# Hybrid decoder step on one core: the loop over seven experts as a run-time loop instead of straight-line code

### Which function is being tuned?

```python
def swiglu(x, w_gu, w_down):
    F = w_down.shape[-2]
    gu = x @ w_gu
    return (jax.nn.silu(gu[..., :F]) * gu[..., F:]) @ w_down

def moe_swiglu(x, w_router, w_gu, w_down):
    logits = jnp.einsum('btd,de->bte', x, w_router).astype(jnp.float32)
    top_val, top_idx = lax.top_k(logits, TOP_K)
    gates = jax.nn.softmax(top_val, axis=-1)
    combine = jnp.einsum('btk,btke->bte', gates,
                         jax.nn.one_hot(top_idx, N_EXP, dtype=jnp.float32)).astype(x.dtype)
    y = jnp.zeros_like(x)
    for e in range(N_EXP):
        y = y + combine[..., e:e + 1] * swiglu(x, w_gu[e], w_down[e])
    return y
```

### What was edited?

On each of the four engines the Python loop over the first seven experts becomes a loop that the engine runs itself. The loop variable `e` is then a register, and so is each wait's total and each expert's address in HBM that is worked out from it. The body of one expert, the order of the work in it, the tiles and the buffers are as before.

```diff
@@ sync
-            for e in range(NE - 1):
+            with sp.Fori(0, NE - 1) as e:
                 for off in range(AHEAD, UNITS + AHEAD):
                     if off == 2 * AHEAD:
                         store_y(e, e + 1)
@@ scalar
-            for e in range(NE - 1):
+            with act.Fori(0, NE - 1) as e:
                 for off in range(2, UNITS + 2):
                     after_unit(e, off)
                     unit_hi(e, off + SPLITS)
@@ vector
-            for e in range(NE - 1):
+            with dve.Fori(0, NE - 1) as e:
                 for off in range(2, UNITS + 2):
                     after_expert_unit(e, off)
                     unit_lo(e, off + SPLITS)
@@ tensor
-            for e in range(NE - 1):
+            with pe.Fori(0, NE - 1) as e:
                 for u in range(2, TURN):
                     expert_unit(e, u, e + 1)
                     if u == ORDER.index(("up", NG - 1, 1)):
```

### Where does the old version spend its time?

The page is one execution under the profiler, slowest core; times in us unless marked ns, Lnnn a source line. Parts: engine busy times, 40 slices in busy tenths (PEclk is TensorE's granted clock), DMA queues, the critical chain, the costliest instruction groups (busy, mean ns, idle before and its releaser), DMA issues.

```text
span 1744.6 us, 21209 instructions
## 1 busy us (share of the span) xinstructions
PE 1668.8 (96%) x8744; PEld 1395.4 (80%) x8745; DVE 1244.4 (71%) x1176; ACT 947.6 (54%) x830; POOL 88.7 (5%) x105
## 2 busy tenths in 40 slices
PE   7999989799999999899999999999999999999994
PEld 4688877799999778668888888888888888888873
DVE  2447764555666412458888888888888888889896
ACT  0345112333333233247777777777777777777762
POOL 3100410000000100010000000000000000000300
PEclk9999999999999998989999999999999999999998
DMA  6724102788883713539999999999999999999990
GB/s 229 230 97 150 47 18 80 249 274 314 287 239 127 247 58 122 192 125 393 380 372 395 372 377 389 374 384 382 373 396 376 375 391 376 381 385 374 384 375 29
DMA packets 217462, 484.99 MB, mean 278 GB/s; under 512 B 7606, under 2 KB 38475, under 8 KB 217315
## 3 DMA queue, kind: packets, MB, share of 16 engines
q1 hardware_dynamic: 205648, 439.99, 69.4%
q0 software_dynamic: 10880, 41.36, 6.9%
q10 hardware_dynamic: 830, 2.21, 0.3%
HBM read 452.43 MB, written 31.24 MB: 277 GB/s over the span
## 4 chain that ended last, share of the span: by engine, by line
PE 92%; DVE 5%; issue 1%; ACT 1%; DMA 0%; DVEq 0%; SPq 0%; ACTq 0%
PE ps L1965 89%; PE ps L1962 4%; DVE sb L1295 1%; DVE split_w L1295 1%; DVE sb L1871 0%; DMA sb<-in_x_sample 0%; DVE sb L1937 0%; DVE sb L1945 0%; ACT split_w L1176 0%; DVE sb L1946 0%; DVE sb L1655 0%; DVE sb L1862 0%; ACT sb L1085 0%; DVE sb L1536 0%; DVE sb L1316 0%
## 5 line engine op out<-in xcount | busy, mean ns | idle before, releaser
L1295 DVE TENSOR_TENSOR split_w<-half_slots,split_w 128x2048 fp32r<-128x2048 f32 x330 | 753.1, 2290 | 177.2 <-ACT split_w L1176 98.9
L1176 ACT ACTIVATE split_w<-half_slots 128x2048 fp32r<-128x2048 f32 x288 | 552.7, 1920 | 172.9 <-PE ps L1965 172.6
L1965 PE MATMUL ps<-split_w,split_xe 128*128 128x512 f32 x2688 | 636.1, 393 | 1.9 <-DVE split_w L1295 1.3
L1965 PEld LDWEIGHTS ps<-split_w,split_xe 128*128 128x128 f32 x2688 | 501.1, 188 | 107.0 <-DVE split_w L1295 2.3
L1965 PE MATMUL ps<-sb 128*128 128x264 f32 (+8 forms) x1976 | 416.4, 370 | 29.9 <-ACT sb L1085 4.4
L1965 PEld LDWEIGHTS ps<-sb 128*128 128x128 f32 (+4 forms) x1976 | 317.3, 190 | 119.6 <-issue 55.6
L1965 PE MATMUL ps<-split_w,split_he 128*128 128x512 f32 x1344 | 314.9, 390 | 3.0 <-DVE split_he L1295 3.0
L1965 PEld LDWEIGHTS ps<-split_w,split_he 128*128 128x128 f32 x1344 | 251.5, 188 | 55.9 <-DVE split_he L1295 4.1
L1965 PE MATMUL ps<-x_hi,split_w 128*128 128x264 f32 x896 | 164.1, 285 | 4.4 <-DVE x_lo L1295 4.4
L1965 PEld LDWEIGHTS ps<-x_hi,split_w 128*128 128x128 f32 x896 | 139.6, 190 | 4.6 <-issue 4.6
L1093 ACT ACTIVATE split_w<-half_slots 128x2048 fp32r<-128x2048 f32 x42 | 80.3, 1914 | 93.8 <-PE ps L1965 93.8
(11 more groups left out here) (239 smaller groups left out, 634.3 us busy)
## 6 DMA issues: line engine op xcount, KB each, us to landing
half_slots<-in_moe_w_gu SPq DMA_DIRECT2D x184, 1024.0 KB, 7.8
half_slots<-in_moe_w_down SPq DMA_DIRECT2D x104, 1024.0 KB, 8.5
late_half<-in_moe_w_gu SPq DMA_DIRECT2D x40, 1024.0 KB, 8.5
half_slots<-in_ffn_w_gu SPq DMA_DIRECT2D x28, 1024.0 KB, 6.9
half_slots<-in_ffn_w_down SPq DMA_DIRECT2D x14, 1024.0 KB, 5.9
sb<-in_a_w_in SPq DMA_DIRECT2D x6, 2048.0 KB, 8.5
sb<-in_w_out SPq DMA_DIRECT2D x4, 2048.0 KB, 7.8
x_sent_rows<-sb POOLq DMA_DIRECT2D x4, 2048.0 KB, 11.8
```

The costliest lines, as they stand in the source:

```text
L1176: act.activation(split_w[:, off % SPLITS, 0, :], halves[half], ACT.Copy).then_inc(sig("unit_hi"), 1)
L1295: return dve.tensor_tensor(o, x0, x1, op)
L1965: return pe.matmul(o, l, r, start=start, stop=stop)
```

### How fast was the old version?

| what | value |
| --- | --- |
| median of 3 runs | 1743.04 us (1735.67 to 1746.40) |
| profiled execution, time | 1746.40 us |
| profiled execution, span | 1744.6 us |
| instructions in the span | 21209 |
| TensorE matmuls busy | 1668.8 us (96%) |
| VectorE busy | 1244.4 us (71%) |
| ScalarE busy | 947.6 us (54%) |
| chain that ended last | PE 92%, DVE 5%, issue 1%, ACT 1% |
| loads of instructions (q8, q14) | 1.16 MB and 0.27 MB |

### What was expected?

The prediction took TensorE to bound the experts, closely fed by ScalarE and VectorE. It summed 1743 + 18 (jumps) + 2 (loop entry) + 9 (register waits) = 1772 us, range 1748 to 1835 us.

### Faster or slower?

New time over old: 1.0066, so slower.

| what | before | after |
| --- | --- | --- |
| median of 8 runs | 1744.72 us (1735.67 to 1748.62) | 1754.70 us (1753.69 to 1757.97) |
| span of the profiled execution | 1744.6 us | 1754.9 us |
| instructions in that span | 21209 | 23216 |
| loads of instructions (q8, q14) | 1.16 + 0.27 MB | 0.75 + 0.20 MB |

The ratio is 1.0066 with a 95% interval of 1.0043 to 1.0090: the kernel is slower by 10 us, with 7.5 to 15.7 us in the interval. The forecast had +29 us.

A forecast was written before the change was run, and what follows sets the result against it.

The forecast's parts named there:

- TensorE bounds the experts, and nothing is taken off it: In the experts, TensorE is busy all 120 us at full clock, about 118 us per expert; the change removes none of its work.
- The feeding chain (ScalarE, then VectorE) has about 0.39 us to spare: VectorE finishes a buffer at 1105.73 us, TensorE returns at about 1106.12; delay beyond 0.39 us costs TensorE directly.
- 3 us for each backward jump, 18 us in all: At six loop turns: about 1.8 us left after slack on feeding engines plus 1.2 us on TensorE per jump.
- 2 us to enter the loops: Entering the engines' run-time loops was put at 2 us in total.
- 0.03 us per unit for waits against registers, 9 us: Waits against computed register values lose 0.03 us per unit over 294 units, 9 us; at 0.2 us, 59 us.
- Its way to be no slower, jumps hidden by queued work: Every sequencer runs far enough ahead to hide jump and register work: about 1745 us; chance of within 1% was 0.23.

### Why was the prediction too high?

The main cause of the slowdown is a reload of ScalarE's function table, 1.28 us in every pass of the run-time loop. ScalarE is 1.41 us late with the next unit, VectorE and TensorE behind it, and TensorE loses 1.16 us for each turn: 7.0 us over six turns and 0.8 us in the first pass, out of 10 us. With one Silu ahead of the loop, which leaves the table in place, the kernel with all four loops took 1746.49 us beside 1746.77 us of the kernel before. With ScalarE alone looping, and no such Silu, it took 1755.48 us.

- **TensorE bounds the experts, and nothing is taken off it: right.** It was busy all 120 us of a window and 119.20 us after, and a delay on the engines that feed it reached it. The direction, slower, came out as forecast, but through a cost that the forecast did not have, and so partly by luck.
- **The feeding chain (ScalarE, then VectorE) has about 0.39 us to spare: right in kind, a little high at this place.** 1.41 us of delay on ScalarE gave 1.16 us on TensorE, so 0.25 us net was hidden.
- **3 us for each backward jump, 18 us in all: the step that failed.** It was priced from ScalarE's tail, where the engine idles 2.16 us between a value load, a jump and its next work, with nothing queued. At the loop's end two things differ. The jump is short: it stands at 892.3 us, and ScalarE's sequencer has its next instruction at 892.53 us, 0.21 us after the branch ends. And the engine has work until 894.9 us, so that not even this shows. With the table kept in place, the turn cost ScalarE 0.98 us from the copy of y to the Silu beside 0.90 us in straight-line code, and TensorE nothing. With TensorE, VectorE and SyncE looping and ScalarE written out, the kernel took 1746.37 us. The kernel with all four loops and the table kept was 1.0009 times as long as the one before, with an interval of 0.9991 to 1.0028, which is 4.9 us at most, and from the first to the last expert it took the same time within 0.1 us (823.4 us and 823.3 us). So the term of 18 us measures zero within that, for the four engines together. Why the jump in the tail is followed by 2.16 us of idle time and the one in the loop is not stays open.
- **2 us to enter the loops: right that there is a cost, wrong in what it is.** It measured 0.8 us, and 0.1 us with the table loaded ahead of the loop (21.14 us from TensorE's first matmul of the experts to its transposes, 21.06 us in straight-line code, 21.88 us in the changed kernel). In straight-line code the table load of the first Silu ran at 773.92 us, ahead of the wait for TensorE; behind a register wait, which is an instruction of its own, it ran at 775.24 us, after the wait, 0.83 us later relative to the expert's start.
- **0.03 us per unit for waits against registers, 9 us: measured zero.** At the three splits ahead of the first turn ScalarE's idle time is 0.71 to 0.88 us with registers and was 0.79 to 0.80 us with constants; it moves by less than the slack, and the kernel with all these waits and no reload is as fast as the kernel before.
- **Its way to be no slower, jumps hidden by queued work: right for the jumps, read from a wrong row.** The 0.39 us of VectorE's idle time that it took for VectorE's jump in the tail do not surround it. That jump stands at 1725.4 us, inside VectorE's work from 1724.50 to 1728.15 us, and the idle time comes after that work.
- **The table load was in no term.** It is what the runs showed in place of the jumps: 7.8 us in all. It could have been read from the kernel before, which has one load ahead of Silu, 1.28 us long, at 773.92 us; the question that was not asked is what the compiler may assume at the head of a loop.

The Trainium skill, "Runtime: NRT & Kernel Launch", section "Instruction fetch mechanics", says that a taken branch to a target outside the fetched pages stalls the engine until they are fetched. The trace of this case shows no stall of that kind where the loops turn: ScalarE's next instruction comes 0.21 us after the branch. Whether the 2.16 us in the tail are one, no run here shows. The Trainium skill, "ScalarE: Activation LUTs", section "What ACT_TABLE_LOAD costs", gives 1283 ns for the load and 1380 ns of drain with it. The trace agrees on the first, 1283 ns seven times, and shows no drain: the load starts 0.02 us after the copy of y ends, and the Silu 0.01 us after the load.

Two more things stay open. The last 24 matmuls of the kernel took 7.4 us at a granted clock of 0.77 in the profiles of the three kernels that lose time at the turns, and 5.8 us at full clock in those of the three that don't, behind the same idle time of 1.84 us; whether the change does this or chance, one profile of each can't say. And the kernel before scatters over 13 us between its eight runs (1735.67 to 1748.62 us), which is why the interval reaches from 7.5 to 15.7 us although the gaps themselves are the same in every pass. What the scatter comes from is open; one trace shows where such a difference lies. The profiled execution with ScalarE written out had a span of 1734.1 us, 10.5 us less than that of the kernel before, and ScalarE's first copy of gathered tokens came 10.5 us earlier in it (752.7 and 763.2 us), with 823.4 us from there to the last: the difference lies ahead of the experts. Beside the 25 later runs of the kernel before, with their median of 1746.77 us, the changed kernel's 1754.70 us is 7.9 us longer, which is what its passes account for.

### What carries over to other kernels?

When straight-line code becomes a run-time loop, look for what the compiler knew across iterations and no longer knows at the loop's head; on ScalarE that is the function table, and one use of the loop's function ahead of the loop gives it back. A jump has no one price: ScalarE's next instruction came 0.21 us after the branch at a loop's turn, and its next work followed 2.16 us of idle time in the tail. Price jumps and register waits from a place like the one that the change makes, with work queued, and not from an idle tail. An engine with little slack before the bounding one passes on nearly all of a small delay, so count each instruction that is added between them.

### What did the runs show of the hardware?

TensorE's granted clock came out differently behind gaps of different length, and this was not expected. Behind a gap of 0.80 us it stayed at 1.00 and 24 matmuls took 5.80 us; behind one of 2.30 us it was 0.77 and they took 7.36 us. The 2.30 us were seen in the kernel without a loop that runs an Exp on ScalarE ahead of each of the first seven experts, and so loads a table twice at each of six boundaries. There this adds 6 x 1.56 = 9.4 us to 6 x 2.66 = 16.0 us from the gaps, and ScalarE's first and last copy of gathered tokens lie 1611.9 - 763.3 = 848.6 us apart, 25.3 us more than before. So the gap of 0.80 us cost 1.16 us, and the one of 2.30 us cost 4.2 us. Behind a gap of 1.84 us, ahead of the kernel's last 24 matmuls, three profiles show 1.00 and three 0.77, so the length of the gap alone does not settle it.

The loop cut the bytes of instructions loaded by a third, from 1.43 to 0.95 MB, and raised the instructions in the span by 2007, most of them register work. Neither moved the time measurably: with the table kept in place, the kernel with all four loops took 1746.49 us beside 1746.77 us.
